# Whole-slab expert loads and split-operand input projections in a two-layer mixture kernel

**Profile.** The page is one execution under the profiler, slowest core; times in us unless marked ns, Lnnn a source line. Parts: engine busy times, 40 slices in busy tenths (PEclk is TensorE's granted clock), DMA queues, the critical chain, the costliest instruction groups (busy, mean ns, idle before and its releaser), DMA issues.

```text
span 1366.2 us, 15251 instructions
## 1 busy us (share of the span) xinstructions
PE 1203.3 (88%) x5734; PEld 864.3 (63%) x5734; DVE 859.0 (63%) x949; ACT 664.2 (49%) x740; POOL 181.7 (13%) x171
## 2 busy tenths in 40 slices
PE   4999979879987999999997699887895999999992
PEld 3564645564465788878776565554554787877871
DVE  0214167782153799999982614368445799999982
ACT  2211146630142788878771312255032877878860
POOL 1010250520002000000002110526001000000001
PEclk9999999999986999999998899889997999999996
DMA  9531135314164899999993341335533999999983
GB/s 380 192 125 62 62 123 186 123 63 185 62 246 170 303 414 399 386 384 397 392 380 134 131 192 62 123 124 185 215 156 120 354 390 380 388 384 387 395 325 109
DMA packets 50590, 327.45 MB, mean 240 GB/s; under 512 B 8128, under 2 KB 11072, under 8 KB 20944
## 3 DMA queue, kind: packets, MB, share of 16 engines
q1 hardware_dynamic: 37360, 288.38, 54.9%
q0 software_dynamic: 8096, 29.40, 5.5%
q10 hardware_dynamic: 5056, 8.64, 1.8%
HBM read 300.15 MB, written 26.25 MB: 239 GB/s over the span
## 4 chain that ended last, share of the span: by engine, by line
PE 35%; DVE 12%; DMA 11%; issue 6%; ACT 4%; POOL 1%; ACTq 0%; DVEq 0%; POOLq 0%
PE banks L893 21%; DMA arena<-in_moe_w_down 7%; PE banks L624 7%; DVE w_lo L1613 3%; PE banks L803 2%; DVE arena L1276 2%; DVE xs L1619 2%; DMA arena<-in_moe_w_up 1%; ACT xs L964 1%; ACT w_hi L964 1%; POOL expert_in L507 1%; DMA arena<-expert_out,idx 1%; PE banks L869 1%; ACT acs L964 1%; DMA expert_in<-rows,idx 1%
## 5 line engine op out<-in xcount | busy, mean ns | idle before, releaser
L1613 DVE TENSOR_TENSOR w_lo<-arena,w_hi 128x2048 fp32r<-128x2048 f32 x192 | 432.0, 2287 | 31.5 <-ACT w_hi L964 31.2
L964 ACT ACTIVATE w_hi<-arena 128x2048 fp32r<-128x2048 f32 x192 | 367.7, 1918 | 132.8 <-DMA arena<-in_moe_w_down 37.8
L893 PE MATMUL banks<-w_hi,xs 128*128 128x512 f32 x1024 | 330.7, 394 | 1.5 <-DVE xs L1619 1.5
L893 PEld LDWEIGHTS banks<-w_hi,xs 128*128 128x128 f32 x1024 | 192.7, 188 | 41.2 <-DVE xs L1619 1.9
L893 PE MATMUL banks<-w_lo,xs 128*128 128x512 f32 x512 | 199.8, 390 | 0.0
L893 PE MATMUL banks<-w_hi,acs 128*128 128x512 f32 x512 | 172.8, 403 | 11.5 <-DVE w_lo L1613 6.2
L964 ACT ACTIVATE arena<-banks 128x512 f32<-128x512 f32 (+3 forms) x104 | 58.4, 573 | 157.4 <-PE banks L624 71.7
L893 PEld LDWEIGHTS banks<-w_hi,acs 128*128 128x128 f32 x512 | 97.8, 191 | 44.7 <-DVE w_lo L1613 15.0
L624 PE MATMUL banks<-ring,actT 128*128 128x256 f32 (+1 forms) x448 | 119.9, 427 | 1.6 <-ACT actT L1032 1.0
L893 PEld LDWEIGHTS banks<-w_lo,xs 128*128 128x128 f32 x512 | 96.3, 188 | 19.1
L624 PEld LDWEIGHTS banks<-ring,actT 128*128 128x128 f32 x448 | 84.9, 191 | 35.6 <-issue 26.6
(11 more groups left out here) (176 smaller groups left out, 1311.7 us busy)
## 6 DMA issues: line engine op xcount, KB each, us to landing
arena<-in_moe_w_gate SPq DMA_DIRECT2D x64, 1024.0 KB, 7.6
arena<-in_moe_w_up SPq DMA_DIRECT2D x64, 1024.0 KB, 8.3
arena<-in_moe_w_down SPq DMA_DIRECT2D x64, 1024.0 KB, 6.9
ring<-in_w_mod SPq DMA_DIRECT2D x20, 2048.0 KB, 7.7
ring<-in_w_in SPq DMA_DIRECT2D x8, 2048.0 KB, 7.9
expert_out<-ring POOLq DMA_DIRECT2D x32, 512.0 KB, 8.8
arena<-in_w_mod SPq DMA_DIRECT2D x4, 2048.0 KB, 19.3
ring<-in_w_out SPq DMA_DIRECT2D x4, 2048.0 KB, 7.8
```

Of the source, the lines that this page charges most:

```text
L893: last = mm(bank, act2[:, a, ka, :], w[b][:, k, 512 * h:512 * h + 512], start=(ka == 0 and a + b == 0), stop=(ka == kk - 1 and a == 1))
L964: return A(o, i, ACT.Copy)
L1613: v.tensor_tensor(w_lo[:, i % 6], raw[:, i % 6, :], w_hi[:, i % 4].bitcast(f32), ALU.subtract).then_inc(S["w_rest"], 1)
```

**Timings so far.**

| what | value |
|---|---|
| median of 3 runs | 1372.22 us (1366.26 to 1381.52) |
| the profiled execution's own time | 1367.92 us |
| its span in the profile | 1366.2 us |
| TensorE (PE) busy | 1203.3 us, 88% |
| VectorE (DVE) busy | 859.0 us, 63% |
| ScalarE (ACT) busy | 664.2 us, 49% |
| GpSimd (POOL) busy | 181.7 us, 13% |
| bytes by DMA | 327.45 MB, mean 240 GB/s |

**Task.**

```python
for l in range(DEPTH):
    need_ctx = l < DEPTH - 1
    mod = c_act @ w_mod[l] + b_mod[l]            # 6 x 1024 shifts, scales, gates
    h = modulate(rms_norm(xl, norm1_g[l]), sh1, sc1)
    hc = modulate(rms_norm(xc, norm1_g[l]), sh1c, sc1c)
    aq, aff, afb, ai, ag, bp, cq, ck, cv = split_in(h @ w_in[l])
    ...                                          # HGRN2, pooling, attention
    xl = xl + ga1 * (jnp.concatenate([oa, ob, oc], axis=-1) @ w_out[l])
    h2 = modulate(rms_norm(xl, norm2_g[l]), sh2, sc2)
    m = grouped_moe(...)                         # over 512 tokens, in layer 1 over 256
    xl = xl + ga2 * m

def grouped_moe(h, router_w, router_b, wg, wu, wd):
    ...
    for e in range(N_EXPERTS):
        a = jax.nn.silu(h @ wg[e]) * (h @ wu[e])
        y = y + combine[:, e:e + 1] * (a @ wd[e]).astype(jnp.float32)
```

**Change tried.** Expert weights are loaded as whole slabs (2 MB, 16 KB per partition) into pairs of the same six half buffers, one semaphore for a pair. The input projections use operands split into float32r high and low parts, three products for one; the low parts replace the float32 values in place, the high parts of the activations take the room of `rows`, and those of the weights three half buffers, one in the arena and two in `mod`. So the biases in `mod` are loaded behind the projections, and GpSimd begins the pooling sums when all projections are done. The small constants come as two arrays laid out on the host, plus the masks; all loads are issued by SyncE, and x comes behind two of the early slabs.

```diff
@@ issue of the loads, SyncE
+                    if (kind, c) == ("m", 4):
+                        bias(l, 2, 4, "modb")
+                    if (kind, c) == ("m", 5):
+                        bias(l, 4, 6, "modb2")
+                        sp.dma_start(gn[:], T["norm2_g"][l:l + 1, :].broadcast_to([P, D])).then_inc(S["gnb"], 16)
...
-            sp.dma_start(x_sb[:], T["rows_in"].rearrange("p (i d) -> p i d", i=NT)).then_inc(S["x_in"], 16)
+            sp.dma_start(first_c[:], T["first_c"]).then_inc(S["modc_in"], 16)
             for s in range(4):
+                if s == 2:
+                    sp.dma_start(x_sb[:], T["rows_in"].rearrange("p (i d) -> p i d", i=NT)).then_inc(S["x_in"], 16)
                 sp.dma_start(early[s], T["w_mod"][0, s].rearrange("p (k n) -> p k n", k=KD)).then_inc(es[s], 16)
             slabs(2)
+            sp.dma_start(second_c[:], T["second_c"]).then_inc(S["consts"], 16)
+            sp.dma_start(masks[:], T["k_masks"]).then_inc(S["consts"], 16)
...
-                def half_loaded(i):
+                def slab_loaded(i):
                     e, m = HALVES[i]
                     kk = KF if m >= 4 else KD
                     src = wts_e[m // 2][e].rearrange("(p k) n -> p (k n)", k=kk)
-                    sp.dma_start(raw[:, i % 6, :], src[:, m % 2 * (SLAB // 2):(m % 2 + 1) * (SLAB // 2)]).then_inc(ml[i % 6], 16)
+                    sp.dma_start(raw[:, i % 6:i % 6 + 2, :].rearrange("p a n -> p (a n)"), src).then_inc(ml[i % 6 // 2], 16)
...
-                for i in range(6, UNITS):
+                for i in range(6, UNITS, 2):
...
-                    E.wait("moe_used", UNITS * l + i - 5)
-                    half_loaded(i)
+                    E.wait("moe_used", UNITS * l + i - 4)
+                    slab_loaded(i)
@@ pooling, GpSimd
                 E.next("bpool", 2)
+                E.wait("proj", sum(len(PROJ[i]) for i in range(l + 1)))
+                for z in Z[1:3]:
+                    E.step(g.memset(z[:, :, :, :], 0.0), "pstep")
@@ head and projections, TensorE
-                    E.wait("modc_in", 16 * 4)
-                    mod_whole(0, 0)
+                    mod_slab(0, 0)
+                    E.wait("modc_in", 16)
+                    mod_spread(0, 0)
...
-                        for k in CHUNKS:
-                            if j is None:
-                                nn = nt2 * P if s == 0 and c < 256 else nq
-                                last = proj(b[:, 0:nn], k, w[:, k, c:c + 128], actT[:, k, 0:nn])
-                            else:
-                                last = proj(b[:, 0:tk[1] - tk[0]], k, actT[:, k, j * P:(j + 1) * P], w[:, k, tk[0]:tk[1]])
+                        for ki, k in enumerate(CHUNKS):
+                            h = 2 * q + (k < 4)
+                            if (c, j) == jobs[0] and ki % 4 == 0:
+                                E.wait("in_rest", 10 * l + h + 1)
+                            if gi == 0:
+                                E.next("h_rest")
+                            w = [z[:, k % 4, :] for z in (in_hi(l, h), in_half(l, h, in_lo))]
+                            a = [h_hi[:, k, :], h_lo[:, k, :]]
+                            for u, t in ((0, 0), (0, 1), (1, 0)):
+                                start, stop = ki + u + t == 0, ki == KD - 1 and u == 1
...
+                                    last = mm(b[:, 0:nn], w[u][:, c:c + 128], a[t][:, 0:nn], start=start, stop=stop)
@@ ScalarE: rounding of the operands, and the constants' issues that go
+            def in_rounded(l, h):
+
+                slab = RING.index(("i", l, IN_ORDER[h // 2]))
+                act.wait_ge(S[f"wl{slab % 2}"], 16 * (slab // 2 + 1))
+                if h >= 3 and h % 2:
+                    act.wait_ge(S["in_used"], 5 * l + (h - 3) // 2 + 1)
+                elif h >= 3:
+                    act.wait_ge(S["proj"], len(PROJ[0]) * l + IN_ENDS[l][(h - 3) // 2])
+                elif h == 2 and l:
+                    act.wait_ge(S["comb"], NT)
+                copy(in_hi(l, h), in_half(l, h, ring)).then_inc(S["in_round"], 1)
...
-                    head_constants()
...
-                else:
-                    gains(1)
-                    bias(1, 2, 6)
...
-                    act.wait_ge(ml[i % 6], 16 * (b16 + i // 6 + 1))
+                    act.wait_ge(ml[i % 6 // 2], 16 * (b16 + i // 6 + 1))
@@ VectorE: what rounding leaves
+            def in_rest(l, h):
+
+                E.next("in_round")
+                v.tensor_tensor(in_half(l, h, in_lo), in_half(l, h, ring), in_hi(l, h).bitcast(f32), ALU.subtract).then_inc(S["in_rest"], 1)
...
+                def h_rest(k):
+
+                    E.next("h_round")
+                    v.tensor_tensor(h_lo[:, k, :], actT[:, k, :], h_hi[:, k, :].bitcast(f32), ALU.subtract).then_inc(S["h_rest"], 1)
```

More of the change, by code:

```diff
@@ L18, in build @@
     NT = TT // P
-    NE = T["router_b"].shape[0]
+    NE = T["moe_w_gate"].shape[1]
     NG = 4
@@ L40, in build @@
         x_sb = sb("x_sb", [P, NT, D])
-        mod = sb("mod", [P, 4, D])
         gn = sb("gn", [P, D])
         modn = sb("modn", [P, L, 2, KD, 2])
[L44 to L47, removed]
         ones = sb("ones", [P, P])
-        headsep = sb("headsep", [P, P])
         masks = sb("masks", [P, len(LEVELS), P], u8)
-        rope = sb("rope", [P, SEQ // P, 2, HD])
-        invcnt = sb("invcnt", [P, 2, SEQ])
-        gain_qk = sb("gain_qk", [P, 2, HD])
         cmix = sb("cmix", [P, KD, 32])
-        spread = sb("spread", [P, P])
         parts = sb("parts", [P, 512])
[L57 to L61, removed]
+        first_c = sb("first_c", [P, T["first_c"].shape[1]])
+        second_c = sb("second_c", [P, T["second_c"].shape[1]])
         small = sb("small", [P, 864])
@@ L73, in build @@
             arena = tsb("arena", [P, 22528])
+            mod = tsb("mod", [P, 4, D])
+        with ExitStack() as turn:
+            tsb = lambda name, shape, dt=f32r: turn.enter_context(nc.sbuf_tensor(name, shape, dt))
+            in_lo = tsb("in_lo", [P, 2, KD, 512])
+            h_lo = tsb("h_lo", [P, KD, TT])
+            h_hi = tsb("h_hi", [P, KD, TT])
+            tsb("below_in_hi", [P, 18944])
+            in_hi_a = tsb("in_hi_a", [P, SLAB // 2])
+            tsb("above_in_hi", [P, 1536])
+            in_hi_m = tsb("in_hi_m", [P, 2, SLAB // 2])
         xs = sb("xs", [P, 2, 2, KD, P], f32r)
@@ L97, in cut @@
             return take
+        take = cut(first_c, 0)
+        spread, ident, pick = take(P), take(P), take(2)
+        modc = take(L * 3 * KD).rearrange("p (l a k) -> p l a k", l=L, a=3)
+        lbr = take(8).rearrange("p (l c) -> p l c", l=2)
+        take = cut(second_c, 0)
+        before, headsep = take(P), take(P)
+        rope = take(SEQ // P * 2 * HD).rearrange("p (j a d) -> p j a d", a=2, d=HD)
+        invcnt = take(2 * SEQ).rearrange("p (c t) -> p c t", c=2)
+        rw = take(KD * 32).rearrange("p (k e) -> p k e", k=KD)
+        expsum, rb, rconst = take(NE), take(NE), take(2 * NE)
+        gain_qk = take(L * 2 * HD).rearrange("p (l a d) -> p l a d", l=L, a=2)
+        gain_o = take(L * HD).rearrange("p (l d) -> p l d", l=L)
+        pool_bd = take(L * 2 * P).rearrange("p (l c v) -> p l c v", l=L, c=2)
+        pool_sc = take(L * 2).rearrange("p (l c) -> p l c", l=L)
         take = cut(arena, 0)
@@ L132, in build @@
         Pb = take(2048).rearrange("p (b k) -> p b k", b=4)
-        PT = [take(1024).rearrange("p (a k) -> p a k", a=2), arena[:, 14336:15360].rearrange("p (a k) -> p a k", a=2)]
+        PT = [arena[:, 15360 - 1024 * a:16384 - 1024 * a].rearrange("p (a k) -> p a k", a=2) for a in range(2)]
         take = cut(arena, 0)
@@ L139, in build @@
         ZW = 272
-        take = cut(rows[:].rearrange("p a b -> p (a b)"), 0)
-        Z = [take(4 * ZW).rearrange("p (c s t) -> p c s t", c=2, s=2) for _ in range(3)]
+        Z = [z[:, a:a + 4 * ZW].rearrange("p (c s t) -> p c s t", c=2, s=2)
+             for z, a in ((arena, 20992), (rows[:].rearrange("p a b -> p (a b)"), 0), (rows[:].rearrange("p a b -> p (a b)"), 4 * ZW))]
         A_s = rows[:].rearrange("p j (h t) -> p j h t", t=P)[:, :, 0:4, :]
-        zeros = arena[:, 19456:19456 + D]
+        zeros = arena[:, 17408:17408 + D]
         xT = arena[:, 0:9216].rearrange("p (k n) -> p k n", k=KD)
@@ L178, in build @@
         m16 = take(16)
-        expsum = take(16)
         rtmp = small[:, 352:864]
@@ L218, in build @@
         QK_TURN = [{12: 0, 15: 1, 18: 2, 21: 3}, {9: 0, 11: 1, 13: 2, 15: 3}]
-        NCONST, NGAIN = 16 * 9, 8
+        NCONST = 16 * 2
+        IN_HI = [in_hi_a[:], in_hi_m[:, 0, :], in_hi_m[:, 1, :]]
         m_ = lambda l, a: [("m", l, s) for s in a]
@@ L234, in build, with in_groups, in_half, in_hi @@
         CHUNKS = (4, 5, 6, 7, 2, 3, 0, 1)
+        def in_groups(l):
+            lat, al = tiles_of(l), NT
+            return [lat, al, 4, 2 + al, 2 + lat]
+        IN_ENDS = [[sum(in_groups(l)[:q + 1]) for q in range(5)] for l in range(L)]
+        def in_half(l, h, z):
```

(108 more changed lines are left out.)

42 lines of the change are left out of this document (20 added, 22 removed).

**Effect.** New time over old: 1.102, so slower.

The change makes the kernel slower: 1515.22 us median of 4 runs (1500.2 to 1532.02) against 1372.95 us (1366.26 to 1381.52, 4 runs). The ratio is 1.102, 95% interval 1.097 to 1.108. The profiled execution took 1500.2 us, its span is 1498.5 us.

A forecast was written before the change was run, and what follows sets the result against it. It took TensorE and DMA as both full in the expert stages, TensorE alone in the projections, and a wait for constants at the start. Sum: 1372 - 19 - 5 + 2 = 1350 us; predicted 1349, range 1325 to 1376.

The forecast's parts named there:

- The expert term, plus 2 us: Expert stages: slab asked for one half later, rounded only when all landed; 0.4 us per expert to gain; plus 2 us, both layers.
- both resources were read as full: Expert stages: TensorE busy 176.4 of 180 us and DMA share 1.00 at 390 GB/s, so two resources full at once.
- The way to the other side: Expert stages: whole-slab granularity starves ScalarE's rounding, 1.2 us for 32 experts, plus 38 us, time 1388 us; no separate chance given.
- Longer runs may raise the rate: Expert loads: longer runs per partition may raise the DMA rate, but TensorE's own work leaves 0.4 us per expert to gain.
- Head and projections, minus 24 us: Start and input projections: minus 5 us from constants in one transfer and an earlier first slab, net minus 19 from split products.
- its own prices: Projections: three split products 0.68 us against 0.87 for a wide float32 product, 0.375 against 0.44 for a narrow one.
- 22 and 14: Projections: us saved by split products in layer 0 (12 wide, 12 narrow groups) and layer 1 (six and 14), before give-backs.
- The price of a split product: Projections: a split product of 256 columns, for which no row existed, estimated at 0.125 us.
- head and projections together were forecast at 17: Start and layer 0: minus 5 us at the start; projections minus 22, giving back 7 for added work and 3 at slab boundaries.
- 7 us less was forecast: Layer 1 projections: minus 14 us, giving back 4 for added roundings and subtractions and 3 at slab boundaries.
- The forecast charged the roundings: Projections: roundings 1.9 us and subtractions 2.3 per half slab, plus activations', 10 us before the first group; gave back 7 and 4.

**Why the prediction was wrong.**

The forecast was 1349 us, 1325 to 1376, for a kernel that takes 1515.22 us, outside the range and on the other side.

**The main cause.** The experts' weights pass through three buffers of one slab each, and a slab of 2 MB is asked for only when TensorE has used both halves of the old one, and is worked on only when all of it has landed. That closes a ring. One turn of it in the trace has a load of 9.3 us, two roundings of 3.7 us, the rounding of x and of the activations with the latter's low part 2.1 us, and products of 7.4 us, 22.6 us in all; the mean is 22.3 us per expert, against 17.8 in the kernel before. With half-slab loads put back into the changed kernel, and nothing else, it took 1367.8 us, 0.997 of the kernel before (0.9945 to 1.0004). With whole slabs alone in the kernel before it took 1477.24 us. So the loads are the cause of the loss, and the rest of the change by itself moves nothing that can be measured. Only together with whole slabs does that rest go with another 34 us, and why is open.

**The expert term, plus 2 us, is the step that failed.** It measured plus 143 us (1510.82 less 1367.8). It said that the slab is asked for one half later and lands later, and then charged nearly nothing for it, as both resources were read as full: TensorE 176.4 of 180 us, DMA share 1.00. Full resources say what the present loads allow, not how much slack the waits have. The slack can be worked out. Six half buffers give a half load six products' time (6 x 2.8 us, 17 us with the transposes) for 7 us of load, 1.9 of rounding, 2.3 of subtraction and 2.8 of products, 14 us before any queue is counted; with the queues of ScalarE and VectorE, one such turn in the trace of the kernel before took 17.7 us, so nothing was left. With slabs in the same room it is the same 17 us for about 9 of load (measured after the change), 1.9 to round the first half, 2.3 to subtract it and 5.5 of products, 18.7 us before any queue. Even with the 7.8 us that a load of half the size showed before, the sum is 17.5. Stated as a ring, it can't fit. The chain before gave a sign of this: in a stage where TensorE was busy for 98% of the time, it ran through the landing of down loads.

**The way to the other side was seen and mis-sized.** It said that slab granularity starves the rounding by 1.2 us per expert, 38 us. That has the right wait and direction. The measured loss is 143 us against the same kernel with half loads, 4.5 us for each of 32 experts, and it has three parts. In the changed kernel, half loads asked for one by one and awaited one by one give 1367.8 us. Awaited in pairs: 1399.09 (one run). Asked for in pairs: 1428.84 (one run). Both: 1476.35. Both and as one transfer of 16 KB per partition: 1510.82. Late issue costs most (61 us), the late wait 31, the two together 109, which is 17 more than their sum, and the single large transfer 34 more.

**Longer runs may raise the rate: they didn't.** In the stretch from 520 to 700 us, in layer 0's experts, the DMA engines moved 320 GB/s at a share of 0.84, 381 per full share, against 390 at 1.00 before. The Trainium skill ("DMA: Bandwidth & Descriptors", section "Bandwidth") gives a larger transfer more bandwidth, for loads issued by GpSimd 341 GB/s at 1 MB and 425 at 16 MB. For one transfer by itself no run here shows it; in this pipeline the doubled transfer of a down slab landed 8.9 us after its issue in the median instead of about 7, and what counts in a ring is that time and not the rate.

**Head and projections, minus 24 us, were minus 4** (1367.8 against 1372.04 us, with an interval that includes no change). The forecast took 19 us from the projections, since three float32r products cost less than one float32 product, and 5 from the start, since the constants come in one transfer. By its own prices its sum was off: 0.19 us for a wide product and 0.065 for a narrow one make 24.5 and 16.4 us for the two layers, not 22 and 14, so that its net would have been minus 24 for the projections alone. The price of a split product held at the full clock: 48 products of 256 columns took 5.76 us, 0.120 each, where 0.125 was estimated. Layer 0 gained at first, too: its attention began at 164.8 us and not at 179.7, 15 us sooner, where head and projections together were forecast at 17. But not by the head: TensorE's first product started at 10.3 us and not at 15.9, and yet the projections began 5.3 us later (53.2 against 47.9), after a wait of 8.0 us for a weight half's subtraction. Two things took the gain back. In layer 1 the subtraction of a weight half stood on VectorE behind the statistics of q and k, their 6.8 us on GpSimd and the work on them, and TensorE waited: from the first sum of layer 0's expert output to the end of layer 1's projections, the changed kernel with half loads took 119.3 us where 115.8 had been taken before, and 7 us less was forecast. After waits TensorE also ran at a lower granted clock: 0.52 from 833.5 to 840 us, in the projections' first 48 products of 512 columns, which took 14.15 us where 48 x 0.228 us is 10.9, and 0.76 from 892 to 904 us. The forecast charged the roundings but not the queues that they stand in.

The second is a move that the forecast passed over. The pooling sums on GpSimd now begin when all projections are done, at 163.4 us. That is no later than before (163.5 us), but the projections now end sooner, so attention starts together with the sums: they run beside it for 28 us, where it had been 11. VectorE's scaling of the attention weights, by shape, first while GpSimd works (160 to 195 us) and then while it is mostly idle (196 to 240 us), both after the change, and last that of the kernel before (175 to 250 us, beside the sums until 190.5):

```profile
L1525 DVE TENSOR_SCALAR arena<-arena,small 128x512 f32<-128x512 f32 x8 | 14.2, 1775 | 0.3
L1513 DVE TENSOR_REDUCE small<-banks 128x2 f32<-128x1024 f32 x6 | 7.3, 1225 | 1.5 <-PE banks L742 1.3
L1514 DVE TENSOR_SCALAR small<-small 128x2 f32<-128x2 f32 x6 | 4.5, 744 | 0.2
```

```profile
L1525 DVE TENSOR_SCALAR arena<-arena,small 128x512 f32<-128x512 f32 x8 | 3.9, 487 | 0.4
...
L1513 DVE TENSOR_REDUCE small<-banks 128x2 f32<-128x1024 f32 x2 | 2.4, 1224 | 1.6 <-PE banks L742 1.6
...
L1514 DVE TENSOR_SCALAR small<-small 128x2 f32<-128x2 f32 x10 | 1.7, 169 | 0.3
```

```profile
L1456 DVE TENSOR_SCALAR arena<-arena,small 128x512 f32<-128x512 f32 x16 | 10.9, 684 | 0.6
```

The same instruction takes 1775 ns beside GpSimd's sums and 487 ns without them; before, the mean of all 16 was 684 ns. The reductions, which read a bank, take 1225 and 1224 ns and are not touched. Attention and the pooling's products behind it, up to the first product of `LEVELS`, took 76.4 us (164.8 to 241.2) where it had taken 67.7 (179.7 to 247.4), and 9 of the 15 us were gone. The first sorted tile of layer 0 was loaded 5.7 us sooner than before. The Trainium skill ("SBUF — State Buffer", section "SBUF: two separate sides") has VectorE and GpSimd share a port pair: a VectorE instruction that runs in a two-port mode, or one that reads two tensors of SBUF against a GpSimd instruction that reads SBUF, competes for it, and whichever starts first holds it for its whole length while "the other fully blocks". The trace agrees, though it does not show the mode: the time is lost inside single instructions, even in one of two elements per partition, which takes 744 ns in place of 169.

**What to carry to other kernels.**

Before a transfer is made larger in the same buffers, write down the ring of one buffer: load, each step of work on it, use, release; then compare its length with the time that the buffers cover. A resource that shows as full tells nothing about this ring's slack, and a load that stands on the chain of a stage whose engine is full is a sign that there is none. When operands get an extra step, look up what stands ahead of it in its engine's queue, and when work moves to another stage, what shares a port with it there.

**What the runs showed of the hardware.**

A down load of 2 MB in one transfer landed 9.3 us after its issue (median 8.9) where two of 1 MB, issued 0.4 us apart, had both landed 7.8 to 8.4 us after the first issue, in a kernel that is otherwise the same (1510.82 against 1476.35 us). Whether the run of 16 KB per partition or the single transfer makes it slower is open. In the change TensorE waited for the activations in each expert, 3.9 us in the turn shown and 2.9 on average; the mean granted clock from 520 to 700 us fell to 0.94 (a part of it at 1.2 and not at 2.4 GHz), and the 24 products behind the wait in that turn ran at a mean granted clock of 0.77 and took 7.4 us where 24 x 0.228, 5.5 us, is their time at the full clock. Products of the identity in that wait brought the granted clock to 1.00, and one turn of the ring went only from 22.6 to 22.2 us: the slow products had hidden a wait for VectorE of nearly the same length. A TENSOR_SCALAR of 128x512 on VectorE took 1775 ns beside GpSimd's sums and 487 ns without them.
